# A hybrid decoder step on one core: the order of TensorE's work in the merged mixing stage, and of the passes of a blocked product

### What is the reference?

```python
x = x + 0.5 * swiglu(rmsnorm(x, norm_ffn1[l]), ffn1_w_in[l], ffn1_w_out[l])
m, k, v, lf, s_fin = token_mix(rmsnorm(x, norm_mix[l]), w_in_mix[l], ..., state0_of(l), attend_of(l))
x = x + m
x = x + 0.5 * swiglu(rmsnorm(x, norm_ffn2[l]), ffn2_w_in[l], ffn2_w_out[l])
...
# token_mix
p = h @ w_in                                   # 1024 -> 3592 columns
o_a, s_fin = hgrn2(a_q, a_f, a_i, a_g, lb, hgrn_gain, state0)
o_f = headnorm(attend(q, k, v, logf), fox_gain)
out = jnp.concatenate([o_a, o_f], axis=-1) @ w_out
...
# attend for the new tokens
s_past = jnp.einsum('bqhd,bkhd->bhqk', qf, k_past) + cq[..., None] + suffix[:, :, None, :]
p = jax.nn.softmax(jnp.concatenate([s_past, s_new], axis=-1), axis=-1)
o = jnp.einsum('bhqk,bkhd->bqhd', p[..., :p_len], v_past)
```

### Which lines change?

In a turn of `mix_tensor` the 128x32 work (levels, scores and values, outputs, the values of FoX) now comes first and in one stretch; the key transposes come behind it, and they are those of the next turn, so that a turn's keys are transposed half a turn earlier. ScalarE's and VectorE's key copies are for the next turn too, and stand later in their turn. `rows` goes behind the key transposes except in the turns where it holds 128x32 work. In `seven_products` the passes are the outer loop and the K tiles the inner one. A probe of two transposes on TensorE and three small VectorE operations in the forget gate's computation is gone.

```diff
@@ forget_products, TensorE
-                pe.wait_ge(const_ready, 3)
-                pe.transpose(ps[:, 7, HALF + 32:HALF + 32 + P].bitcast(F32R), xT_moved[:, 0, 0:P], ident_r[:, :])
-                pe.transpose(ps[:, 7, HALF + 32 + P:HALF + 32 + P + 64], xT[0:64, 0, 0:P], ident[0:64, 0:64])
@@ mix_tensor
             pe.wait_ge(drained, 2 * P_MIX_OUT - 1)
+            keys_tensor(pe, 0)
+            pe.wait_ge(drained, 2 * P_MIX_OUT)
+            pe.wait_ge(gates_done, 2 * H_HG + 1)
             for x in range(TURNS):
+                narrow_rows = x == 4 or x % 8 == 1
                 levels_tensor(pe, x)
-                keys_tensor(pe, x)
-                if x == 0:
-                    pe.wait_ge(drained, 2 * P_MIX_OUT)
-                    pe.wait_ge(gates_done, 2 * H_HG + 1)
-                if x != 3:
+                if narrow_rows:
                     rows_tensor(pe, x)
                 products_tensor(pe, x)
-                if x == 3:
+                outputs_tensor(pe, x)
+                fox_values_tensor(pe, x)
+                keys_tensor(pe, x + 1)
+                if not narrow_rows:
                     rows_tensor(pe, x)
                 late_rows_tensor(pe, x)
-                outputs_tensor(pe, x)
                 if x == 71:
...
-                fox_values_tensor(pe, x)
                 heads_tensor(pe, x)
                 states_tensor(pe, x)
                 fox_tensor(pe, x)
@@ mix_scalar
+            keys_scalar(act, 0)
             for x in range(TURNS):
...
                 fox_copy_scalar(act, x)
-                keys_scalar(act, x)
                 fox_exp_scalar(act, x)
+                keys_scalar(act, x + 1)
                 decode_scalar(act, x)
@@ mix_vector
                 fox_max_vector(dve, x)
-                keys_vector(dve, x)
                 fox_vector(dve, x)
...
                 if x:
                     heads_vector(dve, x)
+                keys_vector(dve, x + 1)
                 rows_vector(dve, x)
@@ seven_products, product()
-                    for k in range(KB):
-                        for n_pass, (w, x) in enumerate(((z_hi, b_hi(s, b)[:, k, :]), (z_hi, b_lo(s, b)[:, k, :]),
-                                                          (z_lo, b_hi(s, b)[:, k, :]))):
-                            mm = pe.matmul(bank(out), w[j][:, a, k * P:(k + 1) * P], x,
+                    for n_pass, (w, x) in enumerate(((z_hi, b_hi(s, b)), (z_hi, b_lo(s, b)), (z_lo, b_hi(s, b)))):
+                        for k in range(KB):
+                            mm = pe.matmul(bank(out), w[j][:, a, k * P:(k + 1) * P], x[:, k, :],
                                            start=(k == 0 and n_pass == 0 and not more),
                                            stop=(k == KB - 1 and n_pass == 2), skip_group_check=True)
```

More of the change, by code:

```diff
@@ L84, in build @@
         xT = at("xT", [P, KD, T], F32, X0)
-        probe_t = const("probe", [H_FX, 64])
-        xT_moved = at("xT_moved", [P, KD, T], F32R, X0)
         n_hi = [at(f"n{f + 1}_hi", [P, KD, T], F32R, Z0 + 24 * f * ROW) for f in range(2)]
@@ L1968, in forget_first_vector @@
             dve.wait_ge(ff_ready, 1)
[L1969 to L1977, removed]
             nc.vector.tensor_scalar(fx_z[:, :], ffT[:, :], f_bias[:, 0:1], None, ALU.add).then_inc(fx_step, 1)
```

### What does the profiler show before the change?

How to read it: one execution, slowest core, us unless ns; L and a number is a source line. 1 busy time by engine, 2 the same in 40 slices (tenths; PEclk the granted TensorE clock), 3 DMA queues, 4 the chain that set the end, 5 groups by cost and what they waited for, 6 DMA issues and landing times.

```text
span 1214.2 us, 29130 instructions
## 1 busy us (share of the span) xinstructions
PE 1197.8 (99%) x11543; PEld 1126.8 (93%) x11543; DVE 882.4 (73%) x1666; ACT 581.4 (48%) x1085; POOL 103.5 (9%) x249
## 2 busy tenths in 40 slices
PE   8999999999999999999999999999999999999998
PEld 8999999999999999997667676699999999999998
DVE  6889838847959799757676676645799748838944
ACT  6354424523434245537676776634255425414534
POOL 1000000000002100001312522123000000000000
PEclk9999999999999999999999999999999999999999
DMA  8133333233333444476999997532143233232322
GB/s 211 56 87 105 114 96 84 84 112 103 93 100 122 149 116 108 113 261 206 341 360 371 349 379 255 204 105 70 53 118 99 88 96 105 88 113 78 96 79 75
DMA packets 195630, 177.33 MB, mean 146 GB/s; under 512 B 11921, under 2 KB 157874, under 8 KB 195250
## 3 DMA queue, kind: packets, MB, share of 16 engines
q1 hardware_dynamic: 194338, 171.93, 45.0%
q0 software_dynamic: 1104, 3.67, 0.8%
q10 hardware_dynamic: 64, 0.02, 0.0%
HBM read 164.42 MB, written 11.16 MB: 145 GB/s over the span
## 4 chain that ended last, share of the span: by engine, by line
PE 92%; DVE 2%; issue 2%; ACT 2%; DMA 0%; POOL 0%; ACTq 0%; DVEq 0%
PE ps L2434 38%; PE ps L2283 37%; PE ps L1081 3%; PE ps L1164 3%; PE ps L2524 2%; PE ps L1179 2%; PE ps L1009 1%; PE ps L842 1%; PE ps L1049 1%; PE ps L1029 1%; DMA gain_rows<-in_norm_final 0%; PE ps L990 0%; PE ps L879 0%; PE ps L2266 0%; PE ps L888 0%
## 5 line engine op out<-in xcount | busy, mean ns | idle before, releaser
L2434 PE MATMUL ps<-b_lo,z_hi 128*128 128x272 f32 x1232 | 357.5, 290 | 0.0
L2434 PE MATMUL ps<-b_hi,z_lo 128*128 128x272 f32 x1008 | 290.7, 288 | 0.0
L2434 PE MATMUL ps<-b_hi,z_hi 128*128 128x272 f32 x1008 | 290.3, 288 | 0.0
L2434 PEld LDWEIGHTS ps<-b_lo,z_hi 128*128 128x128 f32 x1232 | 231.4, 188 | 0.0
L2434 PEld LDWEIGHTS ps<-b_hi,z_hi 128*128 128x128 f32 x1008 | 190.2, 189 | 0.0
L2434 PEld LDWEIGHTS ps<-b_hi,z_lo 128*128 128x128 f32 x1008 | 189.8, 188 | 0.0
L2581 ACT ACTIVATE w_hi<-w_raw 128x1536 fp32r<-128x1536 f32 (+2 forms) x48 | 74.7, 1556 | 161.9 <-PE ps L2283 161.9
L2283 PE MATMUL ps<-g_hi,w_hi 128*128 128x272 f32 x704 | 148.1, 289 | 0.3 <-DVE g_lo L2922 0.3
L2283 PE MATMUL ps<-g_lo,w_hi 128*128 128x272 f32 x704 | 147.6, 288 | 0.0
L2283 PE MATMUL ps<-g_hi,w_lo 128*128 128x272 f32 x704 | 146.8, 287 | 0.0
L3054 DVE SCALAR_TENSOR_TENSOR xT<-ps,xT 128x544 f32<-128x544 f32 x70 | 47.3, 717 | 97.9 <-PE ps L2283 97.9
(11 more groups left out here) (442 smaller groups left out, 2446.2 us busy)
## 6 DMA issues: line engine op xcount, KB each, us to landing
w_raw<-in_ffn_w_in SPq DMA_DIRECT2D x87, 512.0 KB, 5.0
d_keys<-in_cache_k SPq DMA_DIRECT2D x128, 256.0 KB, 5.5
d_values<-in_cache_v SPq DMA_DIRECT2D x124, 256.0 KB, 5.8
w_raw<-in_ffn_w_out SPq DMA_DIRECT2D x48, 384.0 KB, 3.7
w_raw<-in_w_in_mix SPq DMA_DIRECT2D x28, 512.0 KB, 4.8
w_raw<-in_ffn_w_out SPq DMA_DIRECT2D x16, 256.0 KB, 3.0
w_raw<-in_w_out_mix SPq DMA_DIRECT2D x8, 512.0 KB, 6.0
x_scratch<-xT SPq DMA_DIRECT2D x1, 2176.0 KB, 7.6
```

The costliest lines, as they stand in the source:

```text
L2434: mm = pe.matmul(bank(out), w[j][:, a, k * P:(k + 1) * P], x, start=(k == 0 and n_pass == 0 and not more), stop=(k == KB - 1 and n_pass == ...
```

### What were the times without the change?

| | |
|---|---|
| time, median of 3 runs | 1215.15 us (1215.03 to 1216.07) |
| the profiled execution | 1216.32 us, span 1214.2 us |
| PE busy / weight loads | 1197.8 us (99%) / 1126.8 us (93%) |
| DVE / ACT / POOL busy | 882.4 us (73%) / 581.4 us (48%) / 103.5 us (9%) |
| granted TensorE clock | full speed in all 40 slices |
| chain that ended last | PE 92%; DVE 2%; issue 2%; ACT 2% |
| its largest lines | L2434 (`seven_products`) 38%; L2283 (other large products) 37%; L1081 (key transposes) 3%; L1164 (scores) 3% |

### What was predicted before the run?

It took TensorE, busy without a gap from 600 to 620 us, to set the end of the mixing stage. Gains 7.0 + 0.5 + 1.1 + 0.3 less 2 made 6.9 us: 1208 us, range 1202 to 1213.5.

### What happened to the run time?

Change in run time: +0.96%.

The changed kernel takes 1227.24 us (median of 4 runs, 1226.31 to 1228.78) against 1215.61 us of the kernel before (1215.03 to 1217.4, 4 runs): 1.0096 times, 95% interval 1.0080 to 1.0112. It is 11.6 us slower. The profiled executions differ by 10.1 us (spans 1224.3 and 1214.2 us).

The account below looks back on a forecast made before the run.

Parts of the forecast that it names:

- The give-back in the FoX turns: FoX values, following FoX transposes without key transposes between, wait for the copy of the probabilities: 2 us lost over 24 units.
- The 7.0 us for changes of shape: Mixing stage, TensorE: 32 turns with levels change tile shape twice, not four times, at about 0.11 us each: 7.0 us gained.
- 1.1 us for TensorE's waits for key copies: Mixing stage: TensorE's waits for key copies, 1.1 us, should go.
- 0.5 us for late rows: Mixing stage: late rows between products and FoX values add 0.5 us of gain.
- 0.3 for the probe: Two probe transposes on TensorE go: 0.3 us gained.
- The passes: Seven products: the new order of passes should change nothing, as z_hi is loaded again at 188 ns anyway.
- The other side: Most FoX units wait 0.7 us, DMA queues eat the earlier gain: 17 us lost, 1217 to 1225 us; slower 0.07.

### Why the forecast of a faster kernel was wrong

**The main cause.** The new order ties three in-order queues to the middle of TensorE's turn. The key copies of the next turn stand in this turn's queues, and wait there for transposes that TensorE does only behind its 128x32 stretch; what lies behind the copies comes late. In the FoX turns VectorE's waits before key copies go from 2.4 to 15.9 us, ScalarE's waits for VectorE's maxima from 9.2 to 22.2, and TensorE's waits for ScalarE, which are what the time is made of, from 2.0 to 7.3; the FoX turns take 98.2 us in place of 89.7. With the old order put back in the FoX turns alone, on all three engines, the kernel took 1217.08 us in place of 1227.24, and these turns 90.0 us. With VectorE's copy alone put back behind its FoX maxima it took 1222.43 us, with the transposes alone put ahead of the stretch there 1223.54 us: each of the last two undoes a part, neither the whole. How much of the loss each engine's order carries by itself is not shown. The forecast spoke of TensorE's order and never asked what the other engines' moved copies stand behind and in front of: it put that at nothing, and this is the step that failed.

**The give-back in the FoX turns: right place, wrong size.** The forecast said that FoX values, with no key transposes ahead of them, would wait for ScalarE's copy of the probabilities, 2 us in all, from one wait of 0.76 us. These waits went from 1.4 to 5.0 us and those for the exponentials from 0.6 to 2.3, 5.3 us more in all. The row it went by showed ScalarE as it was, not with maxima that come later. With FoX values put behind the transposes again, and VectorE's copy back, the waits for the probabilities were 1.8 us against 2.9 with VectorE's copy back alone, so the missing cover is a real, smaller part.

**The clock.** One wait of 3.05 us was followed by a stretch of 5.4 us at a mean granted clock of 0.68. From these FoX values to the next (714.49 to 719.85 us) TensorE took 5.36 us, and 3.24 before (710.64 to 713.88); 0.4 of it is four small transposes that stood ahead of the values before, so the clock costs about 1.7 us, an estimate. The 5.3 us of waits and these 1.7 are most of the 8.5 us. The Trainium skill, "TensorE: Matmul & The Clock Gate", under HAM oscillation, says that a wait between stretches of matmuls can throttle TensorE again, which it tells of a wait repeated in every K tile. This trace agrees in that half clock came behind the 3.05 us wait, though a single one.

The length of a wait alone does not tell whether half clock follows. Ahead of the transposes of the last head's normalised rows TensorE waits in most of these kernels. With the old FoX turns this wait was 1.68 us and half clock followed (0.66 from 685 to 690 us), with VectorE's copy alone back it was 1.28 us and half clock followed (0.75 in the same stretch); in the changed kernel it was 1.66 us and the clock stayed full (1.00 from 685 to 695 us), as it did with only the passes and the probe changed, where it was 1.26 us. The profiled execution of the changed kernel has one such stretch and a mean granted clock of 0.999; two of its four timed runs have 0.996, so those spent more time at half clock than this one.

**The 7.0 us for changes of shape: right sign, mis-sized.** The forecast counted 32 turns with two changes fewer at 0.11 us each. Over the 27 turns from the first HGRN2 value product of one head to that of three heads later (577.5 to 668.4 us before, 578.0 to 668.9 after, 1,564 matmuls recorded in both), the changes between 128x32 work and other shapes fall from 94 to 60, and the start-to-start times across them sum to 18.8 us in place of 22.6. So 34 changes went, not 54. The prices were about right (by the medians of start to start, 0.13 us from levels to transposes, 0.18 from transposes to scores, 0.32 from scores to transposes), but the transposes now have other wide neighbours, and 17 more such pairs cost 2.7 us. That leaves 1.1 us by these pairs, with some 0.5 us of new waits counted among them. In all, TensorE's time without its waits fell from 89.2 to 86.2 us in these turns, 3.0 us where 54 changes at 0.11 would have given 5.9; about half of the 3.0 is not traced to pairs. The Trainium skill, "TensorEngine Tiling (Array Packing)", under Key Properties, says that a change of tiling mode drains TensorE. The trace agrees in that starts lie further apart across a change, by amounts that the page does not give.

Longer waits took all of it back: 4.7 us in place of 1.7, and the 27 turns took 90.96 us before and 90.88 after. Of the 4.7 us, 3.9 are four stretches in which TensorE stands and the profile names nothing that it waits for (1.47 us up to 598.75, then 0.55, 0.74 and 1.12 us); the kernel before has 0.7 of this kind. Each of the four ends 1.3 to 1.5 us after a 16 KB transfer on the instruction queue (q8 on the profile's page) has landed, and so do the two short ones before. Thirteen such transfers lie in these turns in either trace, so most are not followed by a wait. That TensorE's instructions came late there is a reading that no run tested.

**The turns before FoX lost 3.4 us by time** (1217.08 with the old FoX turns against 1213.64 with the passes and the probe alone). As the 27 turns come out even, the loss lies ahead of them and behind them. The trace of the changed kernel shows new waits where work now comes first in a turn: 0.65 us for the first key copy, 0.77 for the small probabilities of VectorE ahead of the new-row products, 0.4 for the queries, and a wait for ScalarE at the last head's normalisation that is 1.66 us in place of 1.25. How much of the 3.4 us is clock is open: in the one trace with the old FoX turns a turn takes 4.4 us at half clock in place of 2.8. The forecast 1.1 us for TensorE's waits for key copies came to nothing: these waits are still 1.1 us, and 0.7 us without a releaser come on top. The forecast 0.5 us for late rows and 0.3 for the probe had no row behind them, and no run prices either alone.

**The passes were not neutral.** The forecast saw that weights are loaded for each matmul in either order, which holds (188 ns in both), and put 0. From first to last start the blocks of the seven products got shorter by 0.15 us for 504 matmuls (six such blocks) and by 0.65 for 672, together 1.5 us; alone, with the probe gone, this made the kernel 2.0 us faster (0.9985, interval 0.9976 to 0.9995).

**The other side was named with the right place and too little of it.** The strongest way to a slower kernel had most of 24 FoX units wait 0.7 us for the probabilities, with busy DMA queues eating the earlier gain, 1217 to 1225 us. Its own terms, 17 us lost against some 7 gained or none, make 1225 to 1232 us from 1215; that the measured 1227.24 lies in there is luck. TensorE waited in 4 units for the probabilities, one of them behind the last FoX transposes, and 4 times for the exponentials, up to 3.05 us. Nor did DMA queues eat the gain: in both traces every page of the value ring had landed 1.5 us or more before its product.

**Open.** What sets the waits without a releaser is not shown. The one of 1.47 us at 598.75 us stands in the kernels with VectorE's copy back and with early transposes too, and not in those with the old FoX turns and with FoX values behind, though TensorE's order up to there is one and the same. By the medians the old FoX turns give back 10.2 us; the two profiled executions differ by 9.4 us (1226.49 and 1217.13), 8.2 of them in the FoX turns. What ScalarE's place alone costs in the FoX turns was not measured.

### What carries over to other kernels?

When an operation is moved earlier on the busiest engine, write down for each consumer on the in-order engines what it now waits for and what stands behind it: a copy queued one stage early turns into a wait in front of everything else of that engine. Fewer changes of shape on TensorE are worth the pairs that really go less the new pairs (34 fewer and 17 new here), so count them over whole turns. A wait on a busy TensorE can cost more than itself, by the clock that falls behind it.

### What did the runs show of the hardware?

Two things were not expected. The same 3,696 matmuls of 128x272 ran 1.5 us faster, 0.4 ns each, when the passes were outside the K tiles, with the weight loads at 188 ns in both orders; why was not tried. And half clock followed single waits of 3.05, 1.68 and 1.28 us in an otherwise busy stage, but not one of 1.66 us at the place of the last two in another kernel. At half clock a turn took 4.4 us (685.67 to 690.06 with the old FoX turns) that took 2.8 (683.83 to 686.61 with the passes alone) at full clock.
